# Values and softmax sums of two attentions in column tiles of 32 instead of 64

### Which function is being tuned?

```python
# A: neighbourhood attention, 8 heads of 64, keys near the query and 256 context keys
nb_logits = einsum('bhqd,bhkd') * scale + bias          # masked outside 8 x 16 neighbours
p = softmax_f32(concatenate([nb_logits, ctx_logits], axis=-1))
out = einsum('bhrqik,brikhd->brqhd', p_nb, v_blk) + einsum('bhrql,blhd->brqhd', p_ctx, cv)
# B: window attention, 8 query heads on 2 key heads, +-128 keys, 256 context keys, a sink per head
p = softmax_f32(concatenate([band_logits, ctx_logits, sink_col], axis=-1))
out = einsum('bkgnqj,bnjkd->bnqkgd', p_band, v_band) + einsum('bkgnql,blkd->bnqkgd', p_ctx, cv)
```

### What was edited?

The values of a head are split into two column tiles of 32 (dh), each streaming all queries of the step: output partitions 64 dh + 32 hh hold half dh of head hh. The sums take 32 columns of ones; tile (h, hh) streams only half h of the queries of head hh (every other grid row in A, every other 64 queries in B), into columns 0 to 255 of bank 5. The copy out of PSUM takes 768 instead of 1024 columns, Ln and Exp run on 256 instead of 512, and four DMAs per unit place the reciprocals on the partitions of the values. The multiply is a plan entry of its own ("mul"), two steps behind "div". Rows of the branch weights and the sinks are reordered on input. The jobs of the SyncE queue that belonged to "pj" entries move to "over" entries behind "div". `RECS` is 4.

```diff
@@ -329,7 +329,8 @@
             proj("kn", 0, t)
 
     before_att = list(B.freed)
-    steps, units, biased, bands, steps_end, ended = [], [], [], [0], {}, []
+    steps, units, biased, bands, steps_end, ended, rooted = [], [], [], [0], {}, [], []
+    late = []
     slots = {"turn": 0, 0: None, 1: None, 2: None}
 
     def slot(user):
@@ -349,6 +350,7 @@
             u_pj[key] = u
             uses.append(u)
             plan.append(("pj",) + key)
+            late.append(("over",) + key)
 
     queue = [s for br in range(2) for c in range(4) for s in steps_of(br, c)]
     ahead = [("qs", c, t) for c in range(1, 4) for t in range(NT)]
@@ -405,8 +407,13 @@
                 take_exp(s1)
         if s.no in FILL:
             fillers(FILL[s.no])
+        if rooted and rooted[0][1] <= s.no - 2:
+            plan.append(("mul", rooted.pop(0)[0]))
         if ended:
+            rooted.append((ended[0], s.no))
             plan.append(("div", ended.pop(0)))
+            plan += late
+            late.clear()
         while (s.br == 1 or s.no % 2) and done <= i - LOOK[queue[done].br]:
             values_step(queue[done])
             done += 1
@@ -414,10 +421,15 @@
             plan.append(("mask", queue[i - 1]))
     while done < len(queue):
         if ended:
+            rooted.append((ended[0], 0))
             plan.append(("div", ended.pop(0)))
         values_step(queue[done])
         done += 1
+    rooted.append((ended[0], 0))
     plan.append(("div", ended.pop(0)))
+    for s, _ in rooted:
+        plan.append(("mul", s))
+    plan += late
     unit_of = {(u.br, u.c, u.t): u.unit for u in units}
 
     for dc in range(NCH):
@@ -465,6 +477,7 @@
         d_cs = [sem(f"d_cs{i}") for i in range(2)]
         d_mg = [sem(f"d_mg{i}") for i in range(2)]
         d_kv = [sem(f"d_kv{i}") for i in range(2)]
+        d_rec = [sem(f"d_rec{i}") for i in range(2)]
         d_dup = [sem(f"d_dup{i}") for i in range(NT)]
         d_y = sem("d_y")
         v_set, v_sc, a_sct, a_es = [sem(n) for n in ("v_set", "v_sc", "a_sct", "a_es")]
@@ -527,7 +540,7 @@
         bias = [put(f"bias{i}", [128, 2, BIAS_N], BF16, R0 + (40960, 25600, 6944)[i]) for i in range(3)]
         qn = [put(f"qn{i}", [128, T], BF16, R0 + (81920, 56320)[i]) for i in range(2)]
         kn = [put(f"kn{i}", [128, T], BF16, R0 + (87040, 61440)[i]) for i in range(2)]
-        osb = put("osb", [128, 2, 2, 512], F32, R0 + 66560)
+        osb = put("osb", [128, 2, 768], F32, R0 + 66560)
         kvst = [rstd[:, 2, :], put("kvst", [128, 512], F32, R0 + 74752)[:]]
 
         vst = [put(f"vst{i}", [128, 512], F32, R0 + (56320, 58368, 20480, 22528)[i]) for i in range(4)]
@@ -609,6 +622,17 @@
             n = 2 * (s.no % NP)
             return sqb[:, n:n + 2, 0:s.n] if n < 8 else sqc[:, n - 8:n - 6, 0:s.n]
 
+        def half_of(s, h, where, out, prob):
+
+
+            if s.kind == "na":
+                rows, cols = where
+                k = (h - rows.start) % 2
+                prob = prob.rearrange("p (r c) -> p r c", c=cols.stop - cols.start)[:, k::2]
+                return grid(out)[:, (rows.start + k) // 2:(rows.stop + 1 - h) // 2, cols], prob
+            at0, end = (where.start or 0) // 128 * 64, (where.stop or TILE) // 128 * 64
+            return out[:, at0:end].rearrange("p (b j) -> p b j", j=64), prob.rearrange("p (b h j) -> p b h j", h=2, j=64)[:, :, h]
+
         def l_tile(s):
             return tmpn[:, 2 * (s.bias_no % 2):2 * (s.bias_no % 2) + 2, 0:s.n]
 
@@ -634,6 +658,8 @@
 
         def queries(s):
             return qn[s.c % 2][:, tsl(s.t)] if s.br == 0 else qs_tile(s.c, s.t)
+
+        RECS = 4
 
         def pe(e):
             def step_read(s):
@@ -850,13 +876,19 @@
                         e.wait_ge(p_full, s.exp_no + 1)
 
                     for i, (off, n, blk, where) in enumerate(todo):
-                        for b in (4, 5):
+                        opens, closes = s.first and i == 0, s.final and i == len(todo) - 1
+                        for dh in range(2):
                             for hh in range(2):
-                                o = banks[b][64 * hh:64 * hh + 64, :]
+                                at0 = 64 * dh + 32 * hh
+                                o = banks[4][at0:at0 + 32, :]
                                 out = grid(o)[:, where[0], where[1]] if s.kind == "na" else o[:, where]
-                                mm = e.matmul(out, values(s, hh, blk) if b == 4 else one64[:], p_tile(s)[:, hh, off:off + n],
-                                              start=s.first and i == 0, stop=s.final and i == len(todo) - 1,
-                                              skip_group_check=True)
+                                e.matmul(out, values(s, hh, blk)[:, 32 * dh:32 * dh + 32], p_tile(s)[:, hh, off:off + n],
+                                         start=opens, stop=closes, skip_group_check=True)
+                        for h in range(2):
+                            for hh in range(2):
+                                o = banks[5][64 * h + 32 * hh:64 * h + 32 * hh + 32, 0:256]
+                                out, prob = half_of(s, h, where, o, p_tile(s)[:, hh, off:off + n])
+                                mm = e.matmul(out, one64[:, 0:32], prob, start=opens, stop=closes, skip_group_check=True)
                     mm.then_inc(o_full if s.final else p_free, 1)
                 elif what == "mg":
                     dc, t = p[1:]
@@ -995,13 +1027,11 @@
                     if n == 0:
                         e.activation(es[:], sinks, AF.Exp).then_inc(a_es, 1)
                         e.wait_ge(a_es, 1)
-                    if n >= 2:
-                        e.wait_ge(y_done, n - 1)
                     e.wait_ge(o_ev, n + 1)
                     add = 0.0 if s.br == 0 else es[:, s.c:s.c + 1]
-                    e.activation(rstd[:, n % 2, :], osb[:, n % 2, 1, :], AF.Ln, bias=add, scale=1.0).then_inc(o_ln, 1)
+                    e.activation(osb[:, n % 2, 512:768], osb[:, n % 2, 512:768], AF.Ln, bias=add, scale=1.0).then_inc(o_ln, 1)
                     e.wait_ge(o_ln, n + 1)
-                    e.activation(rstd[:, n % 2, :], rstd[:, n % 2, :], AF.Exp, scale=-1.0).then_inc(o_rec, 1)
+                    e.activation(osb[:, n % 2, 512:768], osb[:, n % 2, 512:768], AF.Exp, scale=-1.0).then_inc(o_rec, 1)
                 elif what == "mg":
                     dc, t = p[1:]
                     n = dc * NT + t
@@ -1188,7 +1218,7 @@
                     if n >= 2:
                         e.wait_ge(y_done, n - 1)
                     e.wait_ge(o_full, n + 1)
-                    e.tensor_copy(osb[:, n % 2], ps[:, 4:6, :]).then_inc(o_ev, 1)
+                    e.tensor_copy(osb[:, n % 2], ps.rearrange("p b n -> p (b n)")[:, 4 * TILE:4 * TILE + 768]).then_inc(o_ev, 1)
                 elif what == "mg":
                     dc, t = p[1:]
                     n = dc * NT + t
@@ -1295,15 +1325,19 @@
                             e.wait_ge(sq_add, i - 1)
                         e.tensor_tensor(ssum[:] if c < 7 else sqb[:, 7, :], sqb[:, 0, :] if c == 1 else ssum[:], sqb[:, c, :],
                                         ALU.add).then_inc(sq_add, 1)
-                elif what == "div":
+                elif what == "mul":
                     s = p[1]
                     n = s.unit
-                    e.wait_ge(o_rec, n + 1)
+                    e.wait_ge(d_rec[n % 2], 16 * RECS * (n // 2 + 1))
                     e.wait_ge(o_ev, n + 1)
-                    dst, o, r = yT[:, 4 * s.br + s.c, tsl(s.t)], osb[:, n % 2, 0, :], rstd[:, n % 2, :]
+                    dst, o, r = yT[:, 4 * s.br + s.c, tsl(s.t)], osb[:, n % 2, 0:TILE], rstd[:, n % 2, :]
                     if s.br == 0 and s.t < 4:
-                        dst = dst.rearrange("p (r c b) -> p r b c", r=8, b=4)
-                        o, r = [a.rearrange("p (r b c) -> p r b c", r=8, b=4) for a in (o, r)]
+                        dst = dst.rearrange("p (r h c b) -> p r h b c", r=4, h=2, b=4)
+                        o = o.rearrange("p (r h b c) -> p r h b c", r=4, h=2, b=4)
+                        r = r.rearrange("p (h r b c) -> p r h b c", r=4, h=2, b=4)
+                    else:
+                        dst, o = [a.rearrange("p (r h j) -> p r h j", r=4, h=2) for a in (dst, o)]
+                        r = r.rearrange("p (h r j) -> p r h j", r=4, h=2)
                     e.tensor_tensor(dst, o, r, ALU.mult).then_inc(y_done, 1)
                     if s.br == 0 and s.t == 4:
                         if s.c == 0:
@@ -1369,6 +1403,17 @@
             def load_cs(load):
                 e.dma_start(out=cs_of(load).rearrange("p j n -> p (j n)"), in_=c_cs[load % 4]).then_inc(d_cs[load % 2], 16)
 
+            def spread(s):
+
+                n = s.unit
+                if n >= 2:
+                    e.wait_ge(y_done, n - 1)
+                e.wait_ge(o_rec, n + 1)
+                for h in range(2):
+                    for dh in range(2):
```

(11 more changed lines are left out.)

### What does the profiler show before the change?

One profiled execution on the slowest core, in us unless ns is written; L12 is line 12 of the kernel. 1 busy time (PEld: TensorE's weight loads), 2 busy tenths in 40 slices (PEclk: granted clock), 3 DMA queues, 4 the chain that ended last, 5 costly groups with the idle time before them and its releaser, 6 DMA issues.

```text
span 1849.7 us, 30495 instructions; the slowest of 8 cores (1841.6 to 1849.7 us)
## 1 busy us (share of the span) xinstructions
PE 1769.3 (96%) x10123; PEld 814.6 (44%) x10123; DVE 1132.3 (61%) x1603; ACT 639.2 (35%) x938; POOL 258.6 (14%) x259
## 2 busy tenths in 40 slices
PE   1999999999999999999999999999999999999997
PEld 0434444444444444455434444444444444444443
DVE  1456666666664755667784333458766666666577
ACT  2562111111114756777994222255411111111154
POOL 2000000000003200226661000041100000000042
PEclk7999999999999999999999999999999999999998
DMA  9944313334212552542215111251031111111113
GB/s 193 230 80 68 69 35 69 69 58 72 43 33 94 141 114 60 90 102 52 77 58 126 33 20 35 70 136 47 1 69 35 30 29 20 27 35 35 35 69 160
DMA packets 22645, 130.25 MB, mean 70 GB/s; under 512 B 2656, under 2 KB 4448, under 8 KB 13024
## 3 DMA queue, kind: packets, MB, share of 16 engines
q0 software_dynamic: 14112, 83.02, 25.0%
q1 hardware_dynamic: 8384, 45.29, 6.8%
HBM read 178.67 MB, written 23.59 MB: 109 GB/s over the span
## 4 chain that ended last, share of the span: by engine, by line
PE 86%; DMA 4%; DVE 3%; ACT 3%; issue 3%; POOL 0%; DVEq 0%; ACTq 0%; POOLq 0%
PE ps L700 38%; PE ps L653 21%; PE ps L718 19%; PE ps L857 4%; PE ps L810 2%; DMA adas<-w_ada 2%; DMA bias<-bias 1%; DVE tmpn L1090 1%; ACT hT L952 1%; DMA wslot<-f1w 1%; DVE xT L1084 1%; PE ps L670 1%; PE ps L686 1%; DVE xT L1114 1%; ACT sqb L931 0%
## 5 line engine op out<-in xcount | busy, mean ns | idle before, releaser
L700 PE MATMUL ps<-hT,wslot 128*128 128x512 bf16 x3520 | 824.8, 379 | 5.5 <-ACT hT L952 5.3
L1114 DVE SCALAR_TENSOR_TENSOR xT<-ps,scal,xT 128x512 f32<-128x512 f32 x768 | 543.7, 745 | 209.3 <-PE ps L718 203.2
L700 PEld LDWEIGHTS ps<-hT,wslot 128*128 128x128 bf16 x3520 | 344.4, 98 | 423.3 <-issue 11.3
L718 PE MATMUL ps<-actb,wslot 128*128 128x512 bf16 x1760 | 443.9, 379 | 6.7 <-DVE actb L1102 3.4
L962 ACT ACTIVATE sgb<-ps 128x512 f32<-128x512 f32 x220 | 131.2, 596 | 804.1 <-PE ps L700 803.8
L1102 DVE TENSOR_TENSOR actb<-ps,sgb 128x512 bf16<-128x512 f32 x220 | 152.1, 691 | 200.1 <-PE ps L700 183.7
L718 PEld LDWEIGHTS ps<-actb,wslot 128*128 128x128 bf16 x1760 | 170.4, 98 | 214.1 <-issue 13.5
L653 PE MATMUL ps<-hT,w_g 128*128 128x512 bf16 x640 | 144.7, 379 | 0.0
L1202 DVE TENSOR_TENSOR tmpn<-ps,tmpn 128x512 f32<-128x512 f32 x80 | 55.2, 692 | 120.5 <-PE ps L653 116.8
L952 ACT ACTIVATE hT<-tmpn,scal 128x512 bf16<-128x512 f32 x120 | 82.0, 716 | 73.8 <-DVE tmpn L1090 56.2
L1013 ACT ACTIVATE tmpn<-ps 128x512 f32<-128x512 f32 x80 | 47.7, 597 | 154.4 <-PE ps L653 154.4
(11 more groups left out here) (123 smaller groups left out, 1249.3 us busy)
## 6 DMA issues: line engine op xcount, KB each, us to landing
adas<-w_ada POOLq DMA_DIRECT2D x17, 1024.0 KB, 9.0
wslot<-f1w POOLq DMA_DIRECT2D x11, 1024.0 KB, 9.7
wslot<-f2w POOLq DMA_DIRECT2D x11, 1024.0 KB, 7.9
scrX<-xT SPq DMA_DIRECT2D x5, 2048.0 KB, 7.7
xT<-scrX SPq DMA_DIRECT2D x5, 2048.0 KB, 13.2
xT<-x_fm POOLq DMA_DIRECT2D x8, 1024.0 KB, 44.0
y_fm<-xT SPq DMA_DIRECT2D x8, 1024.0 KB, 4.1
csT<-c_cs SPq DMA_DIRECT2D x15, 512.0 KB, 3.6
```

Of the source, the lines that this page charges most:

```text
L700: mm = e.matmul(banks[u.b], wv[:, c, j * 128:(j + 1) * 128], hT[:, c, tsl(t)], start=(c == 0), stop=(c == 7))
L718: mm = e.matmul(banks[u.b], wdv[:, j, dc * 128:(dc + 1) * 128], act_in[:, j, :], start=(g1 == groups[0] and j == 0), stop=(g1 == g and j = ...
L1114: e.scalar_tensor_tensor(xT[:, HOME[t], dc, :], banks[u.b], scal[:, ph, 2, dc, kind(t):kind(t) + 1], xT[:, HOME[t], dc, :], ALU.mult, ALU. ...
```

### How long did it take before?

| | us |
|---|---|
| time, median of 3 | 1852.92 (1850.83 to 1852.92) |
| profiled execution | 1851.34, span 1849.7 |
| TensorE busy | 1769.3 (96%) |
| VectorE busy | 1132.3 (61%) |
| ScalarE busy | 639.2 (35%) |
| GpSimd busy | 258.6 (14%) |
| values and sums (line 857), first to last start | 715.8 to 979.9 |
| line 857's share of the chain of waits | 4% |
| mean of one reciprocal's Exp of 512 elements (line 1004), 850 to 1200 us | 0.630 |
| mean of one exponential of 1024 elements (line 991), 850 to 1200 us | 1.029 |

### Did it help?

Slower: a run takes 1.2% more time than it did.

The kernel became slower: 1874.23 us against 1852.63 us, ratio 1.0121, 95% interval [1.0109, 1.0134], 21.6 us more. Disturbed runs, in which one die of the chip or both ran at a lower clock (here one of five, 2165.63 us), are left out of every ratio, and of the medians of the last three kernels of the table, which they would shift.

The account below looks back on a forecast made before the run. TensorE was taken to set the pace in both attentions, with ScalarE nearly as full in the second. 18 - 3 - 4 - 1 = 10 us gained, forecast 1843 us, range 1833 to 1856 us.

Parts of the forecast that it names:

- A quarter of the 74 us goes, about 18 us.: Both attentions: four tiles side by side save a quarter of the value and sum products' 74 us, half in each.
- I take off 3 us: Smallest rectangles: eight products instead of four, their halved sums may gain nothing; 3 us off the gain.
- In the second attention I take off another 4 us.: Second attention: ScalarE nearly as full, saving 0.4 us a unit against TensorE's 0.45 us; 4 us off the gain.
- Some 3 us more mostly fit; I charge 1 us for short units.: Reciprocal to multiply: four DMAs and a later multiply mostly fit double-buffered units; 1 us charged for the prompt tile.
- The longer way holds the eviction, 0.5 us in each of 40 units, 1863 us.: Rival: longer copy-to-multiply way holds TensorE, 20 us against 10 us gained, 1863 us; slower by over 0.2% had 0.19.

Follow-up runs that it names:

- the last three kernels of the table: Two bias tables not loaded, in the kernel before, the tiles without copies in old queue order, and the whole change in old order: 1848.29, 1840.93, 1851.48 us.

### Why was the prediction wrong?

The prediction was 1843 us, 10 us faster; measured was 21.6 us slower. **The main cause is the four small DMAs that carry the reciprocals, together with the queue that they share.** With the copies left out, and the waits that belong to them, the kernel took 1851.83 us instead of 1874.23: they cost 22.4 us. In two parts: with only the SyncE queue's other jobs put back to their old place it took 1861.93 us, so 12.3 us come from the rotary tables and key copies that stand on SyncE behind a unit's reciprocal and its four copies; and with that order 10.8 us are left between the kernel with the copies and the one without (1851.14 us), where in turn the copies wait behind rotary jobs, under large loads and at short units. Three steps lead from before to after: the tiles without copies and with the queue in its old order -1.5 us, the copies +10.8, the order of the queue +12.3, together +21.6 us. Taken the other way round the order costs 0.7 us and the copies 22.4: it is the two together that are dear.

- **"A quarter of the 74 us goes, about 18 us."** The array did it. By the starts on TensorE, 64 steps with the context keys save 0.11 us each, 48 steps of the second attention's band 0.11 (0.56 to 0.45), in the first attention 32 steps of two large rectangles 0.11 (0.42 to 0.31), 12 steps of four middle ones 0.10 (0.51 to 0.41) and 12 of four small ones 0.05 us (0.43 to 0.38): 17.6 us, half in each attention. The Trainium skill, TensorE: Matmul & The Clock Gate, Part 3: Packing small matmuls — row/col tiling, says that products placed in separate tiles of the array run at the same time; the trace agrees, with four products of 512 in 0.21 us.
- **"I take off 3 us" for small rectangles.** Too careful: they gained a little too. The step that failed is that the rest would reach the end time in the first attention. 9 - 3 = 6 us were booked there. Without the copies and with the other jobs of the SyncE queue in their old place that attention took 154.9 us against 149.4 us before (median of the eight cores; 156.6 against 153.2 us on the slowest), and with two bias loads of 1.69 MB left out on both sides 144.6 against 146.6 us: 2.0 us of the 6. The rest went into stops of TensorE for its next block of instructions while large loads run, 2.0, 3.6 and 2.6 us long on the slowest core, with a granted clock of 0.86 from 766 to 790 us, and into short waits for ScalarE and VectorE. With those two loads left out the last two stops were gone. The prediction had neither: it took a busy TensorE for one that sets the pace by itself, and gave the instructions of twice as many products no price.
- **"In the second attention I take off another 4 us."** This held: 9 - 4 = 5 us were forecast, and without copies and with the queue's jobs in their old place the second attention took 106.2 us against 110.8 us.
- **"Some 3 us more mostly fit; I charge 1 us for short units."** Mis-sized by ten: 10.8 us, and 10.6 us with the two bias loads left out. The way from reciprocal to multiply is not the median landing of 2.1 us. Before it come the wait behind other jobs of the queue (7.5 us at one place) and four issues of about 0.6 us, and the landing itself took up to 17.5 us. At short units, at rotary jobs and under loads two buffers do not cover that; the prediction went by a mean unit of 5.5 to 6.5 us, where the trace before has units of 2.7 to 9.9 us from one copy out of PSUM to the next. The Trainium skill, DMA: Bandwidth & Descriptors, Anatomy of one DMA — SWDGE (gpsimd) path, gives a DMA issued by GpSimd a fixed cost of about 2.0 us; these are issued by SyncE, and their median of 2.1 us agrees.
- **Not in the sum at all: the queue.** The diff moved SyncE's jobs behind "div", and I read it as bookkeeping. It puts a load that TensorE will need behind a reciprocal that is a whole unit away, and behind its four copies. In the second attention this cost 17.7 us (126.0 against 108.3 us with the jobs in their old place; 15.8 us in the median of the cores); when it was undone, 7.4 us turned up in the first attention instead (165.2 against 157.8 us; 4.0 us in the median). Either order blocks one of the two kinds of job. The price needs both: with the copies gone, and SyncE still waiting for each reciprocal, the late order cost 0.7 us. Which part of the copies does it, their issue (from 902.21 to 905.8 us in one case) or the wait for the multiply of two units before, was not separated.
- **"The longer way holds the eviction, 0.5 us in each of 40 units, 1863 us."** Right in kind. The copy out of PSUM waited for the multiply four times, 11.2 us together, not forty times.
- **The clock** made it dearer: from 900 to 960 us it was granted at 0.89 on average instead of 1.00. After 3.75 us of idling for the key copy, the first two products of 512 took 0.61 us instead of 0.39 us; from 910 to 920 us, where 2.97 us of idling end at 911.8 us, the mean grant was 0.66, between the levels of 2.4 and 1.2 GHz.

The stops without a wait are waits for instructions: in the traces of all eight kernels and cores 105 of them are longer than 0.9 us, and each ends 0.75 to 2.1 us after a packet of 16384 bytes on the instruction queue. The Trainium skill, Runtime: NRT & Kernel Launch, Instruction fetch mechanics, says that each engine gets its instructions in blocks of 16 KiB over a DMA queue of its own, and that this is mostly hidden; the packets have that size, and here it was not hidden. That large loads delay the blocks is shown by leaving two of them out: in the kernel without copies the stops then fell from 3.9 to 8.4 us a core to 0 to 3.2 us, and the time by 10.2 us. How long one block is delayed by a given load was not measured. Nor was it tried to issue the copies from another queue, or as fewer and larger ones.

### What carries over to other kernels?

A saving on the busiest engine is worth what its neighbours in the chain and the DMA engines leave of it: look up for each stage what else is nearly full and which loads run there. A small DMA put between two engines costs its issue, its landing under the heaviest load around it, and the place of everything behind it in its queue. So check at the shortest unit whether the buffers cover it, and keep a prefetch ahead of such copies: behind the wait for a result alone it cost 0.7 us here, behind the wait and four copies 12.3 us. And read a stage on all cores: the slowest core alone hid a gain of 2 us.

### What did the runs show of the hardware that was not expected?

- Twice as many matmuls for the same work meant 10 more packets on the instruction queue in the attentions (34 instead of 24), and stops of TensorE in the middle of accumulation groups, up to 5.8 us long; the kernel before has one such stop, 1.7 us, on one of its eight cores.
- A copy of 64 KB from SBUF to SBUF lands after 2.1 us in the median, and after up to 17.5 us beside loads of a bias table (1.69 MB) and of gate weights (0.77 MB).
- Four column tiles gain a little even with short streams: four rectangles of 72, 93, 93 and 69 queries, with sums of 23 to 62, take 0.38 us in 32 products where 16 products took 0.43 us.
- TensorE resumes 0.75 to 2.1 us (median 1.45) after the end of the 16384-byte instruction packet that it stopped for.
